# Latent token blocks loaded behind the fourth modulation group, and the gelu projection taken block by block

### What does this kernel compute?

```python
mod = silu(cond) @ w_mod + b_mod              # (B, 6*D): sh1, sc1, g1, sh2, sc2, g2
h = rmsnorm(x, norm1_g) * (1 + sc1) + sh1     # D = 1024
z = h @ w_in                                  # D_IN = 9216
zx, zg, zf, zc, zs, zgate = split(z)          # zg: 1024 columns
...
y_a = (gelu(zg) * (h_f + h_b)) @ lru_out      # h_f, h_b: RG-LRU scans over conv(zx)
...
x = x + g1 * (merged @ w_o)
x = x + g2 * ((gelu(ff_a) * ff_v) @ ffn_down) # ConvFFN on h2
```

### What was edited?

On the input queue block 1 now also waits for modulation group 3 to have landed (block 2 waits for block 1, as before). The gelu projection takes both weight groups of a block before it goes to the next block, in both layers. In the first layer TensorE sums the squares of block 1 behind the first unit of this projection and those of block 2 behind the second, and ScalarE's order follows.

```diff
-ZG_ORDER = ((2, 0), (2, 1), (3, 0), (3, 1), (2, 2), (3, 2))
+ZG_ORDER = ((2, 0), (3, 0), (2, 1), (3, 1), (2, 2), (3, 2))
...
-                    if (g, b) == (2, 0) and l == 0:
-                        ones(0, 1, 2, range(8))
+                    if g == 2 and b < 2 and l == 0:
+                        ones(0, 1, b + 1, range(8))
...
             for g in range(4):
                 mod_group(0, g)
-            ones(0, 1, 1, range(8))
...
             squares(0, 1, 0, range(8))
             root(0, 1, 0)
+            scaled(0, 1, 0)
             squares(0, 1, 1, range(8))
-            scaled(0, 1, 0)
+            gelu_zg(0, 2, 0)
             root(0, 1, 1)
             scaled(0, 1, 1)
+            gelu_zg(0, 3, 0)
             squares(0, 1, 2, range(8))
-            gelu_zg(0, 2, 0)
+            gelu_zg(0, 2, 1)
             root(0, 1, 2)
-            gelu_zg(0, 2, 1)
             scaled(0, 1, 2)
             for l in range(DEPTH):
-                for g, b in ZG_ORDER[0 if l else 2:]:
+                for g, b in ZG_ORDER[0 if l else 3:]:
                     gelu_zg(l, g, b)
...
             for b in BLOCKS:
                 h.dma_start(out=xT[:, :, cols(b)], in_=src[b]).then_inc(*M.up("x%d" % b, "in", by=16))
                 w.wait_ge(("x%d" % b, "in"))
+                if b == 0:
+                    w.wait_ge(("ws%d" % WS.slot("mod", 0, 3), "mod", 0, 3))
```

### What does the profiler show before the change?

The page is one execution under the profiler, slowest core; times in us unless marked ns, Lnnn a source line. Parts: engine busy times, 40 slices in busy tenths (PEclk is TensorE's granted clock), DMA queues, the critical chain, the costliest instruction groups (busy, mean ns, idle before and its releaser), DMA issues.

```text
span 2540.3 us, 49900 instructions; the slowest of 8 cores (2529.1 to 2540.3 us)
## 1 busy us (share of the span) xinstructions
PE 2233.5 (88%) x20360; PEld 1004.2 (40%) x20360; DVE 1136.0 (45%) x1488; ACT 955.0 (38%) x1386; POOL 227.4 (9%) x327
## 2 busy tenths in 40 slices
PE   1876869999999899998989686799999999999997
PEld 0333323344444444454433232233444444444443
DVE  2267784118455422331143778611465562222215
ACT  3575771233323422221155667423332252222211
POOL 1011120000001111110001111000000010101000
PEclk9997879999999999998999888899999999999899
DMA  9646451232633554544463133112235342322222
GB/s 203 91 53 79 57 83 20 35 51 34 150 51 50 70 82 68 85 68 53 79 122 48 19 38 50 24 29 50 34 51 134 50 67 35 47 39 31 35 29 100
DMA packets 162927, 158.56 MB, mean 62 GB/s; under 512 B 27920, under 2 KB 144016, under 8 KB 162704
## 3 DMA queue, kind: packets, MB, share of 16 engines
q0 software_dynamic: 146480, 123.05, 34.2%
q1 hardware_dynamic: 16224, 32.31, 3.8%
HBM read 265.79 MB, written 12.62 MB: 110 GB/s over the span
## 4 chain that ended last, share of the span: by engine, by line
PE 74%; DVE 8%; issue 8%; ACT 7%; DMA 2%; DVEq 0%; POOL 0%; ACTq 0%; POOLq 0%
PE ps L486 42%; PE ps L739 9%; PE ps L499 7%; PE ps L625 7%; PE ps L678 2%; DMA ws<-w_mod 2%; PE ps L530 1%; DVE X L1204 1%; PE ps L546 1%; DVE AM L1172 1%; DVE AM L1267 1%; PE ps L479 1%; DVE X L1191 1%; DVE X L1211 1%; ACT AM L916 1%
## 5 line engine op out<-in xcount | busy, mean ns | idle before, releaser
L486 PE MATMUL ps<-hT,ws 128*128 128x512 bf16 x5184 | 1205.8, 387 | 71.8 <-ACT AM L936 19.4
L486 PEld LDWEIGHTS ps<-hT,ws 128*128 128x128 bf16 x5184 | 504.8, 99 | 723.0 <-issue 165.2
L945 ACT ACTIVATE AM<-ps,dpl 128x512 f32<-128x512 f32 x192 | 131.9, 688 | 484.0 <-PE ps L486 466.3
L625 PE MATMUL ps<-AM,ws 128*128 128x512 bf16 x960 | 239.0, 380 | 0.0
L739 PE MATMUL ps<-AM,ws 128*128 128x512 bf16 x1056 | 233.3, 383 | 2.0 <-ACT AM L1018 2.0
L1331 DVE CAST AM<-ps 128x512 bf16<-128x512 f32 x132 | 91.2, 692 | 275.5 <-PE ps L486 275.5
L1018 ACT ACTIVATE AM<-ps,ppt 128x512 f32<-128x512 f32 x132 | 83.7, 685 | 238.1 <-PE ps L499 238.1
L1340 DVE SCALAR_TENSOR_TENSOR AM<-ps,ppt,AM 128x512 bf16<-128x512 f32 x132 | 93.0, 746 | 178.4 <-ACT AM L1018 178.4
L499 PE MATMUL ps<-AM,dg 32*32 32x512 bf16 x7680 | 135.9, 393 | 36.8 <-issue 26.9
L1008 ACT ACTIVATE AM<-ps 128x512 bf16<-128x512 f32 x132 | 79.0, 600 | 231.4 <-PE ps L486 231.4
L823 ACT ACTIVATE AM<-X 128x512 bf16<-128x512 f32 x120 | 71.4, 624 | 224.2 <-DVE X L1369 162.9
(11 more groups left out here) (123 smaller groups left out, 2114.0 us busy)
## 6 DMA issues: line engine op xcount, KB each, us to landing
ws<-w_in POOLq DMA_DIRECT2D x32, 1024.0 KB, 12.7
ws<-w_mod POOLq DMA_DIRECT2D x24, 1024.0 KB, 11.2
ws<-ffn_up POOLq DMA_DIRECT2D x22, 1024.0 KB, 9.3
X<-xS SPq DMA_DIRECT2D x4, 2048.0 KB, 21.7
ws<-ffn_down POOLq DMA_DIRECT2D x8, 1024.0 KB, 9.4
xkeep<-X SPq DMA_DIRECT2D x3, 2048.0 KB, 7.2
X<-xkeep SPq DMA_DIRECT2D x3, 2048.0 KB, 22.3
X<-xP SPq DMA_DIRECT2D x2, 2048.0 KB, 17.0
```

The lines of the kernel that those rows point to most:

```text
L486: i = h.matmul(out, lhsT=ws[:, k, jj * 128:(jj + 1) * 128], rhs=hT[:, k, cols(b)], start=k == 0, stop=k == 7)
L625: i = h.matmul(ps[:, i_, :], lhsT=lhs, rhs=rhs, start=k == 0, stop=k == nk - 1)
L945: h.activation(out=tgs[s], in_=ps[:, bankF("g", l, br, m, b), :], func=AF.Tanh, bias=dcol(l, "hbg", br * 8 + m, 1), scale=0.5).then_inc(*M ...
```

### What were the times without the change?

| what | before |
|---|---|
| time of 3 runs, us | 2550.9, 2719.22, 2706.37 (median 2706.37) |
| the profiled execution's own time, us | 2541.91 |
| its span on the slowest core, us | 2540.3 |
| TensorE matmul busy | 2233.5 us, 88% |
| VectorE busy | 1136.0 us, 45% |
| ScalarE busy | 955.0 us, 38% |
| TensorE busy in 0 to 20, 20 to 40, 40 to 60, 60 to 80, 80 to 100 us | 0.00, 6.05, 4.99, 9.14, 19.71 us |
| granted TensorE clock in the same stretches | 1.00, 1.00, 0.96, 0.70, 1.00 |
| DMA rate in the same stretches | 201, 209, 207, 156, 54 GB/s |

### Did it help?

Change in run time: +0.31%.

The kernel became slower by a small, measurable amount: the ratio of its times to those of the kernel before is 1.0031, with a 95% interval of 1.0017 to 1.0044, about 8 us of 2545, far within 2%. Some executions of either kernel show one die at a lower granted clock and take 2627 to 2874 us; the ratio and the medians used here, 2553.8 us after and 2545.5 us before, leave them out, and the plain medians (2626.72 and 2549.67 us, 11 runs each) contain them.

What follows compares the result with a forecast made beforehand. Transfers and each block's norm chain were taken to bound the first 117 us, matmuls the rest. The projection ending 11 us later, partly regained, was taken as +6 us, 0.2% of the kernel: 2712 us, range 2538 to 2735.

Steps and rivals of the forecast that it cites:

- The base: Whole kernel: +6 us was added to 2706.37 us, the median of three earlier times, giving 2712 us.
- Transfers: First layer: latent blocks held back, fourth modulation group at 42 us instead of 51.6, block 0 modulated at 54 instead of 63.2.
- ScalarE's chain: First layer's gelu projection: ScalarE's new order keeps TensorE waiting; the last two groups end at 128 us, 11 us later.
- Clock: First stage: late latent blocks push back w_in groups and LRU weights, TensorE falls to its low clock; some 60 us.
- What comes back: Sooner transfers or layer 2's block order return up to 15 us; a net loss of 6 us was taken.

### Why was the prediction right in kind and wrong in its number?

The main cause of the measured outcome: in the first layer, ScalarE's new order places the gelus that free the four PSUM banks behind the modulation of the next token block, and TensorE stops twice for 7.48 us. With those gelus alone moved ahead of the modulation, each stop becomes a wait of 1.54 us, the gelu projection ends 6.0 us earlier (122.9 instead of 128.9 us, against 119.7 before the change, medians of the eight cores), and the kernel takes 1.0017 times the time before instead of 1.0031. With the new order alone, the latent blocks loaded early as before, the stops stay 7.48 and 7.49 us long and the ratio is 1.0065. With the gelus moved, about 3 us of loss remain. By the rows of the eight cores they are the earlier start (-7.3 us), more idle time (+3.4 us) and longer matmuls (+7.3 us); no run took these apart.

The step of the prediction that failed is the base of its sum, 2706 us: the kernel before takes 2545.5 us. Its account of the loss was right in kind, and its size came out partly by luck. Point by point, with rows of core 5 where nothing else is said; a *unit* is the gelu projection of one token block with one weight group, 32 matmuls:

- **The base.** The prediction added 6 us to 2706.37 us, the median of three times of the kernel before that spread from 2550.9 to 2719.2 us, which made 2712 us. Measured are 2545.5 us before and 2553.8 us after: the base was 161 us too high, the change is 8 us. Against 2545.5 us, 2712 us would be a kernel 6.5% slower. The profiled execution, 2541.9 us, was at hand and lay below the lowest of the three; on that base the forecast would have been 2548 us. That 2553.8 us lies in the stated range of 2538 to 2735 us says little for the sum, for the range was drawn over the whole spread of the old times. The forecast that the change stays within 2% holds.
- **Transfers.** Foretold: fourth modulation group at 42 us instead of 51.6, block 0 modulated at 54, first unit near 63. Measured: 42.48, 48.31 + 5.75 = 54.06, and 59.96 us. The wait that holds the latent blocks back until that group has landed brings what was expected and a little more; taken away from the changed kernel it costs 6.6 us (median of the cores).
- **ScalarE's chain.** Foretold: that the new order of ScalarE loses more than the early start gains, end of the projection at 128 us, 11 us later than before. Measured: 126.29 us, 9.4 us later, and 9.2 us in the median of the cores. The kind of loss was right; the path to the first stop was not. The prediction, and the description of the change ahead of it, placed the sum of squares of block 2 behind the second unit and let TensorE wait for it there. The code has it behind the third unit (`g == 2 and b < 2` selects the first and the third), and there it costs no wait. The first stop does fall between the second and the third unit, but it is for a PSUM bank, and it is shorter: the third unit was foretold to start at 93.5 us and started at 85.09. That these 8 us shrink to 1.7 at the end is luck. The third unit took 9.52 us instead of 7, TensorE came back from the second stop 16.1 us behind it instead of 14, and the last two units took 15.57 us instead of 14. The second stop, for banks behind block 2's modulation, was foretold as it came.
- **Table loads.** ScalarE loads a function table five times between 60 and 130 us after the change and three times before it, 1.28 us each. They are not what makes the two stops: with the gelus moved there are five as well. The Trainium skill (ScalarE: Activation LUTs, section What ACT_TABLE_LOAD costs) gives 1283 ns, which the trace repeats, and a drain of about 1380 ns beside it; here the gelu starts at 84.24 us behind a load from 82.95, and the load starts 0.02 us behind the modulation, so no such drain shows.
- **Clock.** The lower clock was named only as the way to a large loss, some 60 us, which did not come. It came in small: the unit behind the first stop takes 9.52 us, where 7.07 is usual, and the granted clock of 80 to 100 us is 0.75 instead of 1.00, between the full 2.4 GHz and 1.2 GHz. The Trainium skill (TensorE: Matmul & The Clock Gate, section HAM oscillation — how this bites in real kernels) says that idle gaps between matmuls bring the clock down; the trace agrees: the granted clock was 1.00 from 62.8 to 77.6 us, ahead of the first stop, and 0.50 in the first 5 us behind it.
- **What comes back.** Foretold: that earlier transfers or the block order in layer 2 return part of the 11 us, leaving 6; no row was given for the 5 us. The first unit did start 3 us earlier than foretold. Layer 2 returned nothing that shows: the lag of VectorE's instructions is 9.7 us before its gelu projection and 10.0 us behind it (medians of the cores), and the stop for a gelu in it stays (7.94 us before, 7.82 after). The ratio of the times says about 8 us, with an interval of 4 to 11, so 6 us is not contradicted.

### What carries over to other kernels?

Before an engine's program is reordered, ask for each entry what its execution frees for another engine: a gelu that frees a PSUM bank must not stand behind work that waits for a longer chain, least of all if the engine idles in that wait (here 4.42 us). Giving transfers an order of need pays only if the order of the engines that consume them is changed with it: the same wait was worth -7 us with the gelus moved and +10 us with ScalarE's order of before. And a forecast of a small change is put on a base that the profiled execution confirms: here the base was off by 161 us and the change by 2.

### What was not expected of the hardware?

The two stops for full PSUM banks last as long with the new order alone, where the fourth modulation group lands at 51.32 us instead of 42.48, as in the changed kernel. From the end of the sum of squares ahead of a stop to the end of that stop it is 14.4 us (14.38 to 14.41) for both stops on all eight cores of both kernels. That fits a stop whose end is set by the chain that this sum starts on ScalarE and VectorE (root, reciprocal, modulation, gelu), which no transfer touches. On two cores of the changed kernel the unit inside these 14.4 us took 8.58 us instead of 7.07, at a granted clock of 0.81; the stop behind it was 5.98 and 6.00 us instead of 7.48. A slower unit costs nothing while the engine would have to wait anyway.

Behind a stop it does cost. On core 5 a unit takes 7.07 us behind continuous work and 8.45 to 9.99 us behind a stop or at the start. Closing the two stops took 8.5 us of idle time away, and 3.1 us of that went into longer units (medians of the cores): with the gelus moved, 15.3 us of the units on core 5 ran at a granted clock of 0.50, against 11.1 us with the stops and 4.2 us before the change.
